# The residual add of a three-pass feed-forward stage, taken from VectorE to GpSimd and joined into one instruction

## The chip, the core and the metric

The kernel runs on one NeuronCore of a Trainium2 chip (trn2). Its engines are TensorE (PE in the profile), VectorE (DVE), ScalarE (ACT), GpSimd (POOL) and SyncE (SP); in this kernel only SyncE issues the large DMAs. The metric is device time in microseconds (us), as the median over several executions; less is better. The median before the change is 2535.55 us.

## The reference, cut to what matters

One inference step of an encoder layer, for a prompt of 1024 tokens and 8 x 16 sample tokens together (1152 tokens), model width 1024, feed-forward width 2816, all in float32. The change lies in the half-step feed-forward that stands at the layer's beginning and again at its end:

```python
def half_ffn(x, g, w_up, w_down):
    a, b = jnp.split(rmsnorm(x, g) @ w_up, 2, axis=-1)
    return x + 0.5 * ((jax.nn.silu(a) * b) @ w_down)

xp = half_ffn(xp, norm_ffn1[l], w_ffn1_up[l], w_ffn1_down[l])   # likewise xs; then attention, mLSTM, mixing
xp = half_ffn(xp, norm_ffn2[l], w_ffn2_up[l], w_ffn2_down[l])
y_prompt = rmsnorm(xp, norm_final)
```

The `x +` in half_ffn is the residual add that the change moves.

## The kernel before

`trunk` runs its phases one after the other: load, `ffn` (tag f1), projection, attention and mLSTM, output mixing, `ffn` (tag f2). Activations lie transposed in SBUF: xT is 128 partitions x 8 blocks of the model width x 1152 tokens.

**Arithmetic.** Every float32 product is made of three passes (`product3`, L517 to L519): each operand is split into a high part that TensorE takes without loss and the low rest. ScalarE writes the high part of a weight piece (`split_hi`), GpSimd the low part by a subtraction (L869). On top, the 2x2 block products are done with 7 products in place of 8 (a Strassen-Winograd scheme), so some operands are sums and differences: `weight_term` (L890) makes those of the weights on VectorE.

**Tiles and steps.** A feed-forward has 22 up tiles (UPS = 22) and then 20 down tiles. I number down tiles by m = n - UPS, 0 to 19. Each has 7 steps q = 0 to 6, and one weight slot per step; `step(n, q)` and `slot_no(n, x)` number them. Down tiles come in five rounds of four (ROUNDS): rounds of 2, 2, 2, 2 and 3 column groups of the hidden activations. A step of the first four rounds is 12 matmuls of 288 columns. The hidden activations (xd, 7 operands a round, 2 or 3 loads of 576 KB each) come from DRAM by `load_operand` (L710).

**The order on each engine.** All engines walk the same list of steps, each with its own waits:
- TensorE (`down`) waits for the low part of its slot (lo_ok), for the operand (xd_in) and for a free PSUM bank (`free_bank`: step 6 waits until the accumulate of step 4 is done).
- VectorE adds each step's result onto xT (`accumulate`, L927), then makes the terms of the next tile: two behind step 3, one behind step 4, one behind step 6 (TERMS_AT).
- ScalarE splits a slot when the slot 4 before it has been used (RING = 4, FREED); GpSimd follows with the low part. So the split of slot (m, 5) comes right after step (m, 1).
- SyncE: `load_raw` (L700) loads the weights of tile m + 2 at step (m, 4). It first waits until GpSimd has made all low parts up to slot (m, 6), since the buffer is one of two. Behind it in the same program stand the operand loads of LOAD_AT and the residual loads of REST_AT.

**The residual.** The input x is stored to r_dram at the beginning, since xT is then used for other things. Its 8 blocks e = 0 to 7 come back, one at a time, into two buffers (`res`, K["acc"]'s place and another): `load_residual` (L719) waits, from e = 2 on, until the block that had the buffer is added. `add_residual` (L952) adds a block on VectorE, in two halves of 576 tokens, at steps 1 and 2 of down tile 5 + e. It waits for the load (y_in) and for all accumulates of the tile before (dn_ev). `accumulate` waits for ra_ok at tiles 8 to 15, whose output block has to hold the residual by then. In feed-forward 2 the same happens with f2's buffers.

Of the kernel before, what the change touches and what calls it, by code (L numbers as in the profile page):

```python
# [20 lines left out]
ALU = mybir.AluOpType  # L21
# [500 lines left out]
def ffn(nc, ctx, M, K, w_up, w_down, gain, xT, xT_at, places, h_dram, r_dram, tag, first, last_io=None):  # L522

    sem = lambda n: ctx.enter_context(nc.semaphore(tag + n))
    UPS, ROUNDS = 2 * NG, ((0, 1), (2, 3), (4, 5), (6, 7), (8, 9, 10))
# [6 lines left out]
    def step(n, q):  # L532
        return 8 * n + q if n < 2 else 16 + 7 * (n - 2) + q

    def slot_no(n, x):
        return 4 * n + x if n < 2 else 8 + 7 * (n - 2) + x
# [36 lines left out]
    for r in range(len(ROUNDS)):  # L573
        for q in range(7):
            at, size = OPERAND[r, q]
            s = max(u[2] for u in used if u[0] < at + size and at < u[0] + u[1])
            LOAD_AT.setdefault(max(s + 1, step(UPS + 4 * r - 4, 3 * q)) if r else s + 1, []).append((r, q, s + 1))
            used.append((at, size, step(UPS + 4 * r + 3, q)))
    REST_AT = {step(UPS + 3 + e, 4): e for e in range(8)}
    ADD_AT = {step(UPS + 5 + e, 1 + t): (e, t) for e in range(8) for t in range(2)}  # L580
    done_groups = lambda r: sum(len(x) for x in ROUNDS[:r + 1])

    with ExitStack() as mem, M.scope():
# [15 lines left out]
        res = [M.at(tag + "res0", [P, N_TOK], K["acc_at"]), M.at(tag + "res1", [P, N_TOK], blk_at)]  # L599
# [12 lines left out]
        y_in = [sem(f"y_in{x}") for x in range(2)]  # L612
# [3 lines left out]
        norm = SplitNorm(nc, sem, K, xT, gain, xs, sums, ta, diag, ps, first)  # L616
# [14 lines left out]
        def part(n, row, col):  # L631
            cols = slice(col * P, (col + 1) * P)
            if n < UPS:
                return raw_of(n)[:, 4 * row:4 * row + 4, cols]
            return raw_of(n)[:, row::2, cols]

        def term(n, i):
            if n < UPS:
                return uts[:, i].rearrange("p (k n) -> p k n", k=4)
            return dts[i][:, 0:len(round_of(n)) * P].rearrange("p (k n) -> p k n", n=P)  # L640

        def source(j):
            n, x = OWNER[j]
            if n < 2:
                return part(n, x // 2, x % 2)
            return term(n, SOURCE[x]) if isinstance(SOURCE[x], int) else part(n, *SOURCE[x])

        def slot(u, d, j):
            n, x = OWNER[j]
            if n < UPS:  # L650
                return u[:, j % RING].rearrange("p (k n) -> p k n", k=4)
            return d[:, (j - U_SLOTS) % RING, 0:len(round_of(n)) * P].rearrange("p (k n) -> p k n", n=P)

        def w_hi(j):
            return slot(uw_hi, dw_hi, j)

        def w_lo(j):
            return slot(uw_lo, dw_lo, j)
# [26 lines left out]
        with nc.Block() as block:  # L685
            @block.sync
            def _(sp):
                def load_up(n):
                    at = (n // 2) * 2 * P + (D_FF if n % 2 else 0)
                    sp.dma_start(raw_of(n), up_v[:, :, at:at + 2 * P]).then_inc(w_in[n % 2], 16)  # L690

                def load_raw(n):
                    sp.wait_ge(lo_ok, slot_no(n - 1, 0))
                    if n < UPS:
                        load_up(n)
                        return
                    if n == UPS + 1:
                        sp.wait_ge(lo_ok, U_SLOTS)
                    gs, p = round_of(n), (n - UPS) % 4
                    sp.dma_start(raw_of(n), dn_v[:, 2 * gs[0]:2 * gs[-1] + 2, 2 * p * P:2 * (p + 1) * P])\  # L700
                        .then_inc(w_in[n % 2], 16)

                def load_operand(r, q, s):
                    sp.wait_ge(mm_ok, s)
                    if r:
                        sp.wait_ge(xd_in[q], 16 * done_groups(r - 1))
                    for x in range(STG):
                        sp.wait_ge(st[x], 16 * len(range(x, 7 * done_groups(r), STG)))
                    for kk, g in enumerate(ROUNDS[r]):
                        sp.dma_start(xd[r, q][:, kk].bitcast(F32), h_dram.ap()[g, q]).then_inc(xd_in[q], 16)  # L710

                def load_residual(e):
                    if e < 2:
                        sp.wait_ge(r_st, 16)
                        sp.wait_ge(pl_ok, 7 * NG)
                    else:
                        sp.wait_ge(ra_ok, 2 * (e - 1))
                    k = 2 * (e % 4) + e // 4
                    sp.dma_start(res[e % 2][:], r_dram.ap()[:, k]).then_inc(y_in[e % 2], 16)  # L719

                def store(g, i):
                    o = 7 * g + i
                    sp.wait_ge(pl_ok, o + 1)
                    sp.dma_start(h_dram.ap()[g, PACK[i]], stg[o % STG][:].bitcast(F32)).then_inc(st[o % STG], 16)

                load_up(0)
                load_up(1)
                sp.dma_start(r_dram.ap(), xT[:]).then_inc(r_st, 16)
                for s in range(STEPS):
                    if s in RAW_AT:  # L730
                        load_raw(RAW_AT[s])
                    for g, i in LO_AT.get(s, ()):
                        store(g, i)
                    for r, q, free in LOAD_AT.get(s, ()):
                        load_operand(r, q, free)
                    if s in REST_AT:
                        load_residual(REST_AT[s])
                if last_io is not None:
                    z.load(sp)
                    z.store(sp)  # L740
# [123 lines left out]

            @block.gpsimd
            def _(pool):
                for j in range(SLOTS):
                    pool.wait_ge(hi_ok, j + 1)
                    nc.gpsimd.tensor_tensor(w_lo(j), source(j), w_hi(j).bitcast(F32), ALU.subtract).then_inc(lo_ok, 1)  # L869

            @block.vector
            def _(dve):
                v = nc.vector
# [34 lines left out]
                def accumulate(n, q):  # L908
                    m = n - UPS
                    i = (0, 0, 2, 1, 1, 2, 3)[q]  # L910
                    before = 7 * m + {1: 1, 4: 4, 5: 3}[q] if q in (1, 4, 5) else \
                        7 * (m - 4) + {0: 2, 2: 6, 3: 5, 6: 7}[q]
                    dve.wait_ge(mm_ok, step(n, q) + 1)
                    if q == 0 and m == 0:
                        dve.wait_ge(lo_ok, U_SLOTS)
                    if q == 0 and m in (2, 3):
                        for x in ((0,), (1, 2))[m - 2]:
                            dve.wait_ge(st[x], 16 * len(range(x, 7 * NG, STG)))
                    if q == 0 and 8 <= m < 16:
                        dve.wait_ge(ra_ok, 2 * (m - 7))  # L920
                    y = pairs(y_block(m, i))
                    if m < 4 and q in (0, 2, 3, 6):
                        v.tensor_scalar(y, chain(n, q), 0.5, None, ALU.mult).then_inc(dn_ev, 1)
                        return
                    if before > 0:
                        dve.wait_ge(dn_ev, before)
                    v.scalar_tensor_tensor(y, chain(n, q), 0.5, y, ALU.mult, ALU.add).then_inc(dn_ev, 1)  # L927

                def evict(n, q):
# [9 lines left out]
                    elif n:  # L939
# [4 lines left out]
                            multiply(n, q, (0, 3, 1)[x], src, x + 1)  # L944
                        if q == 6:
                            multiply(n, q, 2, None)

                def add_residual(e, t):
                    k, tok = 2 * (e % 4) + e // 4, norm.tok(t)
                    dve.wait_ge(y_in[e % 2], 16 * (e // 2 + 1))  # L950
                    dve.wait_ge(dn_ev, 7 * (4 + e + 1))
                    v.tensor_tensor(xT[:, k, tok], xT[:, k, tok], res[e % 2][:, tok], ALU.add).then_inc(ra_ok, 1)  # L952

                def combine(g, which):
                    a11, a12, a21, a22 = (x[:] for x in G[g % 2])
# [27 lines left out]
                def rest(n, q):  # L983
                    s = step(n, q)
                    for g, i in LO_AT.get(s, ()):
                        pack_lo(g, i)
                    if s in COMB_AT:
                        combine(*COMB_AT[s])
                    if s - 1 in SUM_HI_AT:
                        norm.sum_low(dve, SUM_HI_AT[s - 1])  # L990
                    for tile, i in TERMS_AT.get(s, ()):
                        weight_term(tile, i)
                    if s in ADD_AT:
                        add_residual(*ADD_AT[s])
                    if last_io is None and n >= UPS + DOWNS - 4:
                        m = n - (UPS + DOWNS - 4)
                        if m and q < 2:
                            add_square(4 * m - 2 + q)
                        if m and q in (3, 6):
                            add_square(4 * m + (3, 6).index(q))  # L1000
# [2183 lines left out]
```

## Time and profile before

| | |
|---|---|
| median of 3 runs | 2535.55 us (2534.14 to 2538.52) |
| the profiled execution | 2538.52 us |
| its span on the core | 2536.7 us |
| TensorE (PE) busy | 2469.3 us, 97% |
| VectorE (DVE) busy | 1651.9 us, 65% |
| ScalarE (ACT) busy | 992.5 us, 39% |
| GpSimd (POOL) busy | 914.1 us, 36% |
| granted TensorE clock, mean | 0.983 |
| DMA queue of SyncE, share of 16 engines | 41.0% |

The shares are averages over stages with different limits. A busy TensorE isn't yet the bound: what counts is whether it has idle before its instructions, and what ended it. The granted clock is 1.00 at 2.4 GHz and 0.50 at 1.2 GHz. A DMA's row tells when SyncE issued it; from issue to landing is told apart, and ends with the last of its 16 parts.

### The profile page before, as it was taken

The page shows a single profiled execution, that of the slowest core. Times are in us where ns is not written, and L with a number is a line of the kernel's source. Part 1 is how long each engine was busy: PE and PEld are TensorE (multiplying, and loading weights), DVE is VectorE, ACT ScalarE, POOL GpSimd, SP SyncE. Part 2 cuts the span into 40 slices and gives each one's busy share as a digit, 9 for nine tenths or more (in the row PEclk, how much of TensorE's full clock was granted, in tenths as well). Part 3 has the DMA queues.
Part 4 walks back from the last instruction along what each step waited for, and adds up shares of the span by engine and source line. Part 5 has one row for each costly group of instructions (what it writes and reads, how often), then busy time and mean ns, then how long its engine had stood idle before and what let it go on. Part 6 is the DMA issues. An engine that isn't in the chain of part 4 may idle for free. (4 is left out here: it accounts for less than half of the span.)

```text
span 2536.7 us, 43065 instructions
## 1 busy us (share of the span) xinstructions
PE 2469.3 (97%) x16970; PEld 2399.8 (95%) x16970; DVE 1651.9 (65%) x2570; ACT 992.5 (39%) x1875; POOL 914.1 (36%) x739
## 2 busy tenths in 40 slices
PE   7999999999998999999998999998999999999997
PEld 7999999999997989999997888998999999999997
DVE  8776766667765328998645653424867576667864
ACT  5444444422233332212557864323434344432223
POOL 1444444444455111212224103421344444444442
PEclk8999999999998999999998999998999999999998
DMA  5343343497634212112334422333234334487751
GB/s 211 114 149 131 140 149 136 152 360 280 261 133 142 64 54 79 52 52 85 100 90 100 60 58 89 126 108 125 89 136 161 127 136 144 144 320 287 292 190 75
DMA packets 227304, 361.47 MB, mean 142 GB/s; under 512 B 39644, under 2 KB 174872, under 8 KB 226720
## 3 DMA queue, kind: packets, MB, share of 16 engines
q1 hardware_dynamic: 227104, 358.72, 41.0%
q8 instruction: 135, 2.21, 0.4%
q14 instruction: 65, 0.53, 0.1%
HBM read 231.21 MB, written 126.26 MB: 141 GB/s over the span
## 5 line engine op out<-in xcount | busy, mean ns | idle before, releaser
L517 PE MATMUL f1ps<-f1xs_lo,f1w_hi 128*128 128x288 f32 x1248 | 369.0, 296 | 3.7 <-DVE f1xs_lo L417 3.7
L517 PE MATMUL f2ps<-f2xs_lo,f2w_hi 128*128 128x288 f32 x1248 | 368.3, 295 | 3.7 <-DVE f2xs_lo L417 3.7
L519 PE MATMUL f1ps<-f1xs_hi,f1w_hi 128*128 128x288 f32 x1248 | 369.2, 296 | 0.0
L519 PE MATMUL f2ps<-f2xs_hi,f2w_hi 128*128 128x288 f32 x1248 | 368.7, 295 | 0.0
L518 PE MATMUL f1ps<-f1xs_hi,f1w_lo 128*128 128x288 f32 x1248 | 368.6, 295 | 0.0
L518 PE MATMUL f2ps<-f2xs_hi,f2w_lo 128*128 128x288 f32 x1248 | 368.1, 295 | 0.0
L517 PE MATMUL d_ps<-xn_lo,d_w_hi 128*128 128x384 f32 x864 | 298.5, 345 | 6.9 <-POOL xn_lo L297 5.3
L518 PE MATMUL d_ps<-xn_hi,d_w_lo 128*128 128x384 f32 x864 | 293.6, 340 | 0.0
L519 PE MATMUL d_ps<-xn_hi,d_w_hi 128*128 128x384 f32 x864 | 293.5, 340 | 0.0
L517 PEld LDWEIGHTS f1ps<-f1xs_lo,f1w_hi 128*128 128x128 f32 x1248 | 235.1, 188 | 5.1 <-POOL f1w_lo L869 4.1
L517 PEld LDWEIGHTS f2ps<-f2xs_lo,f2w_hi 128*128 128x128 f32 x1248 | 234.7, 188 | 4.7 <-issue 3.9
L518 PEld LDWEIGHTS f1ps<-f1xs_hi,f1w_lo 128*128 128x128 f32 x1248 | 235.1, 188 | 0.1
L519 PEld LDWEIGHTS f1ps<-f1xs_hi,f1w_hi 128*128 128x128 f32 x1248 | 235.2, 188 | 0.0
L519 PEld LDWEIGHTS f2ps<-f2xs_hi,f2w_hi 128*128 128x128 f32 x1248 | 234.8, 188 | 0.0
L518 PEld LDWEIGHTS f2ps<-f2xs_hi,f2w_lo 128*128 128x128 f32 x1248 | 234.7, 188 | 0.1
L1565 POOL TENSOR_TENSOR d_w_lo<-d_raw,d_w_hi 128x1024 fp32r<-128x1024 f32 x36 | 86.4, 2399 | 406.6 <-ACT d_w_hi L1430 406.6
L517 PE MATMUL f1ps<-f1xd,f1dw_hi 128*128 128x288 f32 x616 | 182.7, 297 | 3.4 <-issue 2.8
L517 PE MATMUL f2ps<-f2xd,f2dw_hi 128*128 128x288 f32 x616 | 183.1, 297 | 3.0 <-issue 2.8
L1859 DVE TENSOR_SCALAR_CACHE_REDUCE sel_hits<-DM,sel_cand 128x1024 uint8<-128x1024 f32 (+6 forms) x217 | 184.9, 917 | 1.1
L519 PE MATMUL f2ps<-f2xd,f2dw_hi 128*128 128x288 f32 x616 | 183.2, 297 | 0.0
L518 PE MATMUL f2ps<-f2xd,f2dw_lo 128*128 128x288 f32 x616 | 182.7, 297 | 0.0
L519 PE MATMUL f1ps<-f1xd,f1dw_hi 128*128 128x288 f32 x616 | 182.6, 296 | 0.0
(416 smaller groups left out, 6069.1 us busy)
## 6 DMA issues: line engine op xcount, KB each, us to landing
h_dram<-f1stg SPq DMA_DIRECT2D x77, 576.0 KB, 3.3
f1xd<-h_dram SPq DMA_DIRECT2D x77, 576.0 KB, 8.0
h_dram<-f2stg SPq DMA_DIRECT2D x77, 576.0 KB, 3.3
f2xd<-h_dram SPq DMA_DIRECT2D x77, 576.0 KB, 8.1
f1raw<-in_w_ffn_up SPq DMA_DIRECT2D x22, 1024.0 KB, 6.4
f2raw<-in_w_ffn_up SPq DMA_DIRECT2D x22, 1024.0 KB, 6.4
d_raw<-in_w_in SPq DMA_DIRECT2D x35, 512.0 KB, 5.1
p_dram<-stage SPq DMA_DIRECT2D x24, 576.0 KB, 3.4
```

The lines of the kernel that those rows point to most:

```text
L517: nc.tensor.matmul(out, w_hi, x_lo, start=first, stop=False, skip_group_check=onto)
L518: nc.tensor.matmul(out, w_lo, x_hi, start=False, stop=False, skip_group_check=onto)
L519: return nc.tensor.matmul(out, w_hi, x_hi, start=False, stop=final, skip_group_check=onto)
L1565: nc.gpsimd.tensor_tensor(w_lo[:, n0 % 2], raw[:, n0 % 2], w_hi[:, n0 % 2].bitcast(F32), ALU.subtract).then_inc(lo_ok, 1)
L1859: v.tensor_scalar(hits[:, off:off + L], views[j], limit, None, ALU.is_ge, ALU.add, accum_out=cnt[:, j:j + 1]).then_inc(cnt_ok, 1)
```

## The change

The residual add leaves VectorE. GpSimd now adds a block in one instruction of 1152 tokens, right behind the low part of slot 5 of down tile 5 + e. The residual's load moves in SyncE's program from step (3 + e, 4) to step (5 + e, 3), written as `step(UPS + 4 + e, 10)`. The counts of ra_ok are halved, since there is one add in place of two.

```diff
--- before.py
+++ after.py
@@ -576,8 +576,8 @@
             s = max(u[2] for u in used if u[0] < at + size and at < u[0] + u[1])
             LOAD_AT.setdefault(max(s + 1, step(UPS + 4 * r - 4, 3 * q)) if r else s + 1, []).append((r, q, s + 1))
             used.append((at, size, step(UPS + 4 * r + 3, q)))
-    REST_AT = {step(UPS + 3 + e, 4): e for e in range(8)}
-    ADD_AT = {step(UPS + 5 + e, 1 + t): (e, t) for e in range(8) for t in range(2)}
+    REST_AT = {step(UPS + 4 + e, 10): e for e in range(8)}
+    ADD_AT = {slot_no(UPS + 5 + e, 5): e for e in range(8)}
     done_groups = lambda r: sum(len(x) for x in ROUNDS[:r + 1])
 
     with ExitStack() as mem, M.scope():
@@ -714,7 +714,7 @@
                         sp.wait_ge(r_st, 16)
                         sp.wait_ge(pl_ok, 7 * NG)
                     else:
-                        sp.wait_ge(ra_ok, 2 * (e - 1))
+                        sp.wait_ge(ra_ok, e - 1)
                     k = 2 * (e % 4) + e // 4
                     sp.dma_start(res[e % 2][:], r_dram.ap()[:, k]).then_inc(y_in[e % 2], 16)
 
@@ -864,9 +864,17 @@
 
             @block.gpsimd
             def _(pool):
+                def add_residual(e):
+                    k = 2 * (e % 4) + e // 4
+                    pool.wait_ge(y_in[e % 2], 16 * (e // 2 + 1))
+                    pool.wait_ge(dn_ev, 7 * (4 + e + 1))
+                    nc.gpsimd.tensor_tensor(xT[:, k], xT[:, k], res[e % 2][:], ALU.add).then_inc(ra_ok, 1)
+
                 for j in range(SLOTS):
                     pool.wait_ge(hi_ok, j + 1)
                     nc.gpsimd.tensor_tensor(w_lo(j), source(j), w_hi(j).bitcast(F32), ALU.subtract).then_inc(lo_ok, 1)
+                    if j in ADD_AT:
+                        add_residual(ADD_AT[j])
 
             @block.vector
             def _(dve):
@@ -917,7 +925,7 @@
                         for x in ((0,), (1, 2))[m - 2]:
                             dve.wait_ge(st[x], 16 * len(range(x, 7 * NG, STG)))
                     if q == 0 and 8 <= m < 16:
-                        dve.wait_ge(ra_ok, 2 * (m - 7))
+                        dve.wait_ge(ra_ok, m - 7)
                     y = pairs(y_block(m, i))
                     if m < 4 and q in (0, 2, 3, 6):
                         v.tensor_scalar(y, chain(n, q), 0.5, None, ALU.mult).then_inc(dn_ev, 1)
@@ -945,12 +953,6 @@
                         if q == 6:
                             multiply(n, q, 2, None)
 
-                def add_residual(e, t):
-                    k, tok = 2 * (e % 4) + e // 4, norm.tok(t)
-                    dve.wait_ge(y_in[e % 2], 16 * (e // 2 + 1))
-                    dve.wait_ge(dn_ev, 7 * (4 + e + 1))
-                    v.tensor_tensor(xT[:, k, tok], xT[:, k, tok], res[e % 2][:, tok], ALU.add).then_inc(ra_ok, 1)
-
                 def combine(g, which):
                     a11, a12, a21, a22 = (x[:] for x in G[g % 2])
                     if which == 0:
@@ -990,8 +992,6 @@
                         norm.sum_low(dve, SUM_HI_AT[s - 1])
                     for tile, i in TERMS_AT.get(s, ()):
                         weight_term(tile, i)
-                    if s in ADD_AT:
-                        add_residual(*ADD_AT[s])
                     if last_io is None and n >= UPS + DOWNS - 4:
                         m = n - (UPS + DOWNS - 4)
                         if m and q < 2:
```

How this moves the instructions, at three places. The names: f1res_286 and f1res_287 are the two residual buffers, f1draw the raw down weights, f1xd_326 and so on the operands of the next round, f1dts the weight terms, f1dw_hi and f1dw_lo a slot's high and low part, f1ps PSUM.

SyncE around down tiles 4 and 5 of feed-forward 1, before (-) and after (+):

```order
 L700 DMA f1draw<-in_w_ffn_down 128x4x256 [waits f1lo_ok]
-L719 DMA f1res_287<-r_dram 128x1152 [waits f1pl_ok,f1r_st]
 L710 DMA f1xd_326<-h_dram 128x1152 [waits f1st1,f1st0,f1st2,f1xd_in2,f1mm_ok]
 L710 DMA f1xd_326<-h_dram 128x1152
 L710 DMA f1xd_327<-h_dram 128x1152 [waits f1st1,f1st0,f1st2,f1xd_in3,f1mm_ok]
 L710 DMA f1xd_327<-h_dram 128x1152
-L700 DMA f1draw<-in_w_ffn_down 128x4x256 [waits f1lo_ok]
-L719 DMA f1res_286<-r_dram 128x1152 [waits f1ra_ok]
+L719 DMA f1res_286<-r_dram 128x1152 [waits f1pl_ok,f1r_st]
+L700 DMA f1draw<-in_w_ffn_down 128x4x256 [waits f1lo_ok]
```

The first row is the weight issue of tile 4. Before, block 1 (f1res_287) stands right behind it, ahead of the operand loads; after, block 0 (f1res_286) stands there, behind four operand loads and right ahead of the next weight issue.

GpSimd in down tile 5 of feed-forward 1, after (L869 is L875 in the changed file, the new add is L871):

```order
L875 TENSOR_TENSOR f1dw_lo<-f1dts_270,f1dw_hi 128x256 [waits f1hi_ok]
L875 TENSOR_TENSOR f1dw_lo<-f1draw,f1dw_hi 128x256 [waits f1hi_ok]
L871 TENSOR_TENSOR xT<-xT,f1res_286 128x1152 [waits f1dn_ev,f1y_in0]
L875 TENSOR_TENSOR f1dw_lo<-f1dts_271,f1dw_hi 128x256 [waits f1hi_ok]
L875 TENSOR_TENSOR f1dw_lo<-f1draw,f1dw_hi 128x256 [waits f1hi_ok] x2
```

The L871 row is new; before, the low parts of slots 4, 5, 6 and of the next tile's slots 0 and 1 stand in the same order without it.

VectorE in the same tile, before:

```order
L927 SCALAR_TENSOR_TENSOR xT<-f1ps,xT 128x576 [waits f1dn_ev,f1mm_ok] x2
L952 TENSOR_TENSOR xT<-xT,f1res_286 128x576 [waits f1dn_ev,f1y_in0]
L927 SCALAR_TENSOR_TENSOR xT<-f1ps,xT 128x576 [waits f1dn_ev,f1mm_ok]
L952 TENSOR_TENSOR xT<-xT,f1res_286 128x576 [waits f1dn_ev,f1y_in0]
L927 SCALAR_TENSOR_TENSOR xT<-f1ps,xT 128x576 [waits f1dn_ev,f1mm_ok]
L890 TENSOR_TENSOR f1dts_268<-f1draw 128x256 [waits f1lo_ok,f1w_in0]
L890 TENSOR_TENSOR f1dts_269<-f1draw,f1dts_268 128x256 [waits f1t_ok,f1lo_ok,f1w_in0]
```

After the change the two L952 rows are gone and the rest stands as it did.

## Rows read from the trace of the kernel before

**Rows 1.** TensorE's groups, 589 to 679 us (last three: busy us, mean ns, idle before).
```profile
L517 PE MATMUL f1ps<-f1xd,f1dw_hi 128*128 128x288 f32 x226 | 66.9, 296 | 0.0
```

**Rows 2.** VectorE's timeline in tile 5 (first: start us, duration us; last: idle before).
```profile
592.41 0.76 DVE L927 SCALAR_TENSOR_TENSOR xT<-f1ps,xT 128x576 f32<-128x576 f32 x1 [0.83 <-PE f1ps L519]
...
596.52 0.64 DVE L890 TENSOR_TENSOR f1dts<-f1draw 128x256 f32<-128x256 f32 x1
...
597.64 0.75 DVE L927 SCALAR_TENSOR_TENSOR xT<-f1ps,xT 128x576 f32<-128x576 f32 x1
```

**Rows 3.** The residual add's line (count, duration min/median/max, first and last start).
```profile
L952 DVE TENSOR_TENSOR xT<-xT,f1res x16: 1025/1134/1234, 593.1 to 673.2; 128x576 f32<-128x576 f32 x16
```

**Rows 4.** SyncE's DMA issues, from windows of the timeline.
```profile
584.19 0.38 SPq L700 DMA_DIRECT2D f1draw<-in_w_ffn_down  x1
...
586.63 0.43 SPq L710 DMA_DIRECT2D f1xd<-h_dram  x1
...
595.35 0.38 SPq L700 DMA_DIRECT2D f1draw<-in_w_ffn_down  x1
...
598.01 0.46 SPq L710 DMA_DIRECT2D f1xd<-h_dram  x1
...
606.53 0.38 SPq L700 DMA_DIRECT2D f1draw<-in_w_ffn_down  x1
...
607.98 0.51 SPq L719 DMA_DIRECT2D f1res<-r_dram  x1
...
640.05 0.38 SPq L700 DMA_DIRECT2D f1draw<-in_w_ffn_down  x1
...
642.48 0.44 SPq L710 DMA_DIRECT2D f1xd<-h_dram  x1
...
662.43 0.38 SPq L700 DMA_DIRECT2D f1draw<-in_w_ffn_down  x1
...
665.49 0.44 SPq L710 DMA_DIRECT2D f1xd<-h_dram  x1
```

**Rows 5.** GpSimd's timeline, the splits of slots 5 and 6 of tile 5.
```profile
592.96 0.74 POOL L869 TENSOR_TENSOR f1dw_lo<-f1draw,f1dw_hi 128x256 fp32r<-128x256 f32 x1 [0.83 <-ACT f1dw_hi L751]
...
594.58 0.75 POOL L869 TENSOR_TENSOR f1dw_lo<-f1dts,f1dw_hi 128x256 fp32r<-128x256 f32 x1 [0.88 <-ACT f1dw_hi L751]
```

**Rows 6.** SyncE's waits, 584 to 680 us (waited for: total, times, longest).
```profile
SPq L700 <- POOL f1dw_lo L869: 74.9, 9, 9.2
```

**Rows 7.** GpSimd's other tensor_tensor instructions, two lines.
```profile
L1589 POOL TENSOR_TENSOR m_wb<-m_wb,causal_p_sb x8: 1277/1286/2274, 1185.0 to 1301.3; 128x512 f32<-128x512 f32 x8
...
L1565 POOL TENSOR_TENSOR d_w_lo<-d_raw,d_w_hi x36: 2353/2402/2416, 788.6 to 1314.5; 128x1024 fp32r<-128x1024 f32 x36
```

**Rows 8.** Landing of the issues of 586.63, 598.01, 607.98, 642.48, 665.49 (last: us).
```profile
f1xd<-h_dram SPq DMA_DIRECT2D x1, 576.0 KB, 9.5
...
f1xd<-h_dram SPq DMA_DIRECT2D x1, 576.0 KB, 10.3
...
f1res<-r_dram SPq DMA_DIRECT2D x1, 576.0 KB, 7.2
...
f1xd<-h_dram SPq DMA_DIRECT2D x1, 576.0 KB, 8.9
...
f1xd<-h_dram SPq DMA_DIRECT2D x1, 576.0 KB, 10.5
```

**Rows 9.** Windows: busy PE, PEld, DVE, ACT, POOL; clock, DMA share, GB/s.
```profile
593.00:594.00 1.00, 1.00 (x10) 1.00 (x9) 1.00 (x2) 0.00 (x0) 0.70 (x1) 1.00 1.02 419
```

**Rows 10.** Windows, same columns, two stretches at a lower clock.
```profile
2266.40:2272.40 6.00, 6.00 (x25) 6.00 (x26) 5.32 (x8) 2.10 (x4) 2.91 (x3) 0.50 1.02 406
...
1345.00:1354.00 9.00, 7.54 (x36) 7.17 (x35) 3.86 (x19) 7.37 (x21) 8.47 (x8) 0.50 0.71 178
```

**Rows 11.** GpSimd and VectorE at 708 us.
```profile
708.04 1.44 POOL L869 TENSOR_TENSOR f1dw_lo<-f1draw,f1dw_hi 128x384 fp32r<-128x384 f32 x1 [0.94 <-ACT f1dw_hi L751]
...
708.73 1.16 DVE L890 TENSOR_TENSOR f1dts<-f1draw,f1dts 128x384 f32<-128x384 f32 x1
```

## The prediction

> **What bounds the kernel now.** I read the page's chain of waits first: it runs along TensorE's product3 lines, and TensorE is busy for 97% of the span. Then the groups of TensorE instructions in the stretch of feed-forward 1 that the change touches: between 589 and 679 us the matmuls have 0.0 us of idle before them [rows 1]. In this stretch a lighter VectorE can give nothing back; only what makes TensorE wait moves the time. So I read the timelines of VectorE, GpSimd and the DMA issues over one down tile, to find what is late next.
>
> I count tiles as m = n - UPS, 7 steps each. The weight issues of three tiles stand at 584.19, 595.35 and 606.53 [rows 4]: 11.17 us a tile, 1.60 a step. The accumulate of step 1 of tile 5 starts at 592.41 [rows 2], 0.06 behind its step's end; so the tile starts at 592.35 - 3.2 = 589.15 and its step 6 at 598.75.
>
> **What VectorE gives up.** 16 adds of 1.13 us in each feed-forward [rows 3], 18 us of its time. No TensorE idle stands behind them [rows 1], so the term is 0; below zero it could go by 0.1 us a tile at best (a rival). The Trainium skill's page "Perfetto Trace Analysis", section "Optimizing Scalar/DVE Operations", says that offloading a saturated VectorE may make sense; by that rule there is a gain, and that rival is where it belongs.
>
> **What GpSimd takes on.** 8 adds of 128x1152 f32 in each feed-forward; the trace has none. An f32 add of 512 columns takes 1.286 us and a subtraction of 1024 takes 2.402 [rows 7]: 2.18 ns a column between them, so 2.68 for 1152 columns; the 512 row times 2.25 gives 2.89. I take 2.7 (the 1024 row is nearest), bounds 2.6 and 2.9. GpSimd's split of slot 5 ends at 592.96 + 0.74 = 593.70, that of slot 6 is at 594.58 to 595.33 [rows 5], and TensorE needs slot 6 at 598.75. An add that began at once would move the split's end to 593.75 + 2.7 + 0.04 + 0.75 = 597.2: 1.5 us early, no cost. But it doesn't begin at once. It waits for y_in, and behind it in GpSimd's queue stand all later weight splits.
>
> **When the residual block lands.** SyncE gets to a tile's weight issue when GpSimd's split is done: it waited for that 9 times, 74.9 us in total [rows 6], and 595.35 is right behind the split's end at 595.33. In the changed order the residual is issued one tile later, behind the operand loads, last of the burst: for block 0 it is weights (584.19), 4 operand loads, residual. The burst moves the same bytes as now, where the residual stands ahead of the operands; so its last landing now tells when the residual will be there. The last operand load is issued at 586.63 and lands 9.5 later [rows 4, 8]: L = 11.9 us from the weight issue. The next four-load burst, 598.01 + 10.3, gives 12.9, and the one of 640.05, 642.48 + 8.9, gives 11.4 [rows 4, 8]. I take L = 12.0. During the burst the DMA engines are full (share 1.02, 419 GB/s) [rows 9]. Where the residual already stands behind 2 operand loads it is issued at 607.98 and lands 7.2 later: L = 8.6. With 6 operand loads and no residual the last lands at 665.49 + 10.5, 13.6 behind 662.43 [rows 4, 8]; one more transfer of 576 KB at 419 GB/s adds 1.4: L = 15.0.
>
> GpSimd comes to its wait at 593.70, 9.5 after the weight issue. Block 0, at 596.1, is 2.4 late, as any block behind 4 loads; the one behind 6 is 5.5 late, those behind 2 are in time if the queue has not slipped before.
>
> **The loop that this closes.** Let R be the landing of a block. The add ends at R + 0.05 + 2.7, the split of slot 6 at 0.04 + 0.74 after that, and TensorE's step 6 starts at R + 3.6. SyncE issues the next weight load only behind that split, so at R + 3.6 too, and the next residual is last of the burst that begins there: it lands at R + 3.6 + L. The period is 15.6 us with four loads, 12.2 with two, 18.6 with six, against a tile of 11.17. TensorE runs dry in every tile, and slips further in each.
> - From R0 = 596.1 seven periods follow: blocks 1, 3, 4 and 5 behind four loads, 2 and 6 behind two, 7 behind six. 7 x 3.6 + 4 x 12.0 + 2 x 8.6 + 15.0 = 105.4, so R7 = 701.5, and step 6 of tile 12 starts at 705.1. Now it starts at 598.75 + 7 x 11.17 = 676.9. Late by 28.2.
> - Feed-forward 2 has the same order and the same shapes: 28.2 again. Sum 56.4. Behind tile 12 TensorE has no idle in which to make it up.
>
> **The clock.** TensorE would wait 15.6 - 11.2 = 4.4 us in a four-load tile and 7.4 in the six-load one. Behind a wait in feed-forward 2 the granted clock is 0.50, that is 1.2 GHz, for 6.0 us with 25 matmuls, 0.24 each against 0.13 at 2.4 GHz (a step of 1.60 has 12); elsewhere it is 0.50 for 9 us on end [rows 10]. A stretch of 6 to 9 us at half clock loses 3 to 4.5, about the 4.4 that TensorE would wait again anyway. So inside the loop, where DMA and GpSimd set the pace, it costs nearly nothing; it is paid behind the last wait and in the two-load tiles, which have 1.0 to spare. I take 4.5 per feed-forward, bounds 0 and 9: 9 in all.
>
> **The port that VectorE and GpSimd share.** A VectorE subtraction with both inputs in SBUF began at 708.73 while a GpSimd split ran (708.04 to 709.48), and ended at 709.89, 0.41 behind the split [rows 11]: it stood still until then. So an add of 2.7 us that is running when the next tile's terms are due (596.52 now, step 4's accumulate behind them at 597.64 [rows 2]) would hold back that accumulate, and with it step 6. In the loop the add begins 10.4 us into the tile and the terms are due at 7.1, so they are done: price 0. In tile 5 R0 comes 7.0 into the tile; step 6 then starts at R + 4.65, 1 us once, swallowed by the next wait.
> The Trainium skill's "SBUF — State Buffer", section "SBUF: two separate sides", has it that whichever of the two starts first keeps the pair for its whole instruction while the other blocks. It speaks against this change even where the residual is in time, and is a rival below.
>
> **Sum.** The profiled execution took 2538.5 (its span 2536.7 and 1.8 around it), 3.0 above the median of the runs. 2538.5 + 56.4 + 9 = 2604; from the median 2535.55 it is 2601, and that is what I predict.
>
> **Rivals.**
> - Late, but not in a loop. If the bursts followed TensorE and not the delayed split, each four-load tile (5 with block 0) would cost 2.0 (step 6 at 7.0 + 4.65 into the tile instead of 9.6), the six-load one 4, the others 0: 14 per feed-forward, 2564. Against it: SyncE's waits for GpSimd [rows 6]. Chance 0.08.
> - Not slower. The mechanism: the burst's last transfer lands within 9.5 us of the weight issue, so that each add begins at once, with 1.5 us left; that point decides. For it: step 4's accumulate ends 0.36 ahead of the step that needs it (597.64 + 0.75 against 598.75 [rows 2]), so VectorE is close, and lighter it might save 0.1 a tile: 2534 to 2536. Against it: the shortest four-load burst above ends 11.4 behind its weight issue [rows 4, 8]. Chance 0.04.
> - In time, but the port costs: the terms stand still until the split behind the add ends (597.2), step 4's accumulate ends near 599.2 and step 6 starts 0.5 late, 16 times: 2544. Against it: the same landing. Chance 0.03.
> - The clock stays down. At 0.50 throughout, a tile takes 12 x 7 x 0.24 = 20.2 us and TensorE is its own bound: 9 more in 8 tiles, twice, 2680. For it: a wait comes in every tile. Against it: TensorE works most of the time between them, and the clock came back while it did. Chance 0.08.
> - The forecast has 0.77. Its own range: 2583 (L = 11.4 and no clock term) to 2622 (add 2.9, L 0.4 longer, clock 9 in each).
>
> A measurement of this kernel tells some 0.2%, 5 us, from no change. Slower by more: 0.77 + 0.08 + 0.08 + 0.03 = 0.96; same 0.03; faster 0.01. As range I give 2580 to 2625, which leaves out most of the rivals.
>
> **What would show it.** After: GpSimd adds of about 2.7 us with idle before them of 2 us in tile 5 and up to 6 later, ended by the residual's landing; weight issues of tiles 5 to 11 some 15.6 apart, 12.2 twice and 18.6 once; TensorE idle ahead of step 6, about 28 us in each feed-forward, ended by GpSimd's split. Wrong would be residuals that land ahead of the operand loads, no GpSimd idle before the adds, or weight issues that keep 11.2 us.

## The result, and the profile after

The changed kernel takes 2596.07 us (median of 4 runs, 2594.3 to 2600.3) against 2535.72 us for the kernel before (here the median of 4 runs): 60.4 us more, a ratio of 1.024 with a 95% interval of 1.0222 to 1.0257. The prediction was 2601 us, with 2580 to 2625 as its range.

The page of the changed kernel, part 1 and part 4 (busy us, share, instructions; then the chain by engine and by line):

```profile
PE 2482.4 (96%) x16970; PEld 2411.0 (93%) x16970; DVE 1638.4 (63%) x2538; ACT 991.7 (38%) x1875; POOL 956.5 (37%) x755
...
PE 26%; DMA 3%; POOL 1%; DVE 1%; SPq 1%; issue 0%; ACT 0%; DVEq 0%; ACTq 0%
PE f2ps L517 8%; PE f2ps L519 8%; PE f2ps L518 8%; DMA f2res<-r_dram 3%; POOL xT L871 1%; SPq L710 0%; POOL f2dw_lo L875 0%; DVE z_res L511 0%; PE f2ps L482 0%; ACT z_junk L491 0%; DVE f2ta L402 0%; PE f2ps L370 0%; PE f2ps L395 0%; DVE f2x
```

TensorE has the same 16970 matmuls as before, for which it is busy 2482.4 us in place of 2469.3, and the chain of waits now has the landing of f2res (3%), GpSimd's add (1%) and SyncE's issues in it. Before, there was nothing but TensorE above 1%.

Who waited for whom in feed-forward 1, 584 to 735 us of the changed kernel (waited for: total us, times, longest), and the same for SyncE:

```profile
POOL xT L871 <- DMA f1res<-r_dram: 30.4, 8, 8.4
...
PE f1ps L517 <- POOL f1dw_lo L875: 16.4, 5, 6.7
PE f1ps L517 <- DVE xT L935: 4.4, 3, 2.1
...
SPq L700 <- POOL f1dw_lo L875: 121.1, 11, 13.5
```

The first row is the wait that the change has made: GpSimd stood 30.4 us in all, 8 times, until a residual block landed. The second and third are TensorE's idle behind it, 20.8 us where there was none [rows 1]. The last row answers to [rows 6]: SyncE's weight issues wait for GpSimd's split as they did, but longest 13.5 us in place of 9.2.

The loop stands in SyncE's timeline. Weight issues (L700) and residual issues (L719) of feed-forward 1:

```profile
585.18 0.38 SPq L700 DMA_DIRECT2D f1draw<-in_w_ffn_down  x1
...
587.67 0.37 SPq L719 DMA_DIRECT2D f1res<-r_dram  x1
...
600.74 0.38 SPq L700 DMA_DIRECT2D f1draw<-in_w_ffn_down  x1
...
603.57 0.39 SPq L719 DMA_DIRECT2D f1res<-r_dram  x1
...
616.27 0.38 SPq L700 DMA_DIRECT2D f1draw<-in_w_ffn_down  x1
...
628.69 0.38 SPq L700 DMA_DIRECT2D f1draw<-in_w_ffn_down  x1
...
704.65 0.38 SPq L700 DMA_DIRECT2D f1draw<-in_w_ffn_down  x1
```

They answer to [rows 4]. The first four weight issues are 15.56, 15.53 and 12.42 us apart, where they were 11.17 apart before; eight such intervals take 704.65 - 585.18 = 119.5 us in place of 89.4. The landing of the two residuals issued at 587.67 and 603.57 (last column: us from issue):

```profile
f1res<-r_dram SPq DMA_DIRECT2D x1, 576.0 KB, 9.4
...
f1res<-r_dram SPq DMA_DIRECT2D x1, 576.0 KB, 9.3
```

So they land 11.9 and 12.1 us behind their weight issue. GpSimd and VectorE around these two landings (start us, duration us; last: idle before):

```profile
597.16 2.68 POOL L871 TENSOR_TENSOR xT<-xT,f1res 128x1152 f32<-128x1152 f32 x1 [2.49 <-DMA f1res<-r_dram]
597.25 2.88 DVE L898 TENSOR_TENSOR f1dts<-f1draw 128x256 f32<-128x256 f32 x1
...
611.64 0.76 DVE L935 SCALAR_TENSOR_TENSOR xT<-f1ps,xT 128x576 f32<-128x576 f32 x1
...
612.95 2.61 POOL L871 TENSOR_TENSOR xT<-xT,f1res 128x1152 f32<-128x1152 f32 x1 [4.81 <-DMA f1res<-r_dram]
...
618.82 0.76 DVE L935 SCALAR_TENSOR_TENSOR xT<-f1ps,xT 128x576 f32<-128x576 f32 x1 [4.84 <-PE f1ps L519]
```

The add of tile 5 waits 2.49 us for its DMA, that of tile 6 4.81 us. The next weight issue stands 3.6 us behind the first landing (597.1 to 600.74) and 3.4 behind the second (612.9 to 616.27), and opens the burst at whose end the next residual lands.

### The profile page after: what moved, and what is told of

Same layout as the page of the kernel before. It is cut to its first block and busy times, and to the rows that moved or that the text cites. A ratio compares the mean times of both kernels' runs of the same rounds, so it can differ in the third digit from the quotient of the medians.

```text
span 2595.0 us, 43033 instructions
## 1 busy us (share of the span) xinstructions
PE 2482.4 (96%) x16970; PEld 2411.0 (93%) x16970; DVE 1638.4 (63%) x2538; ACT 991.7 (38%) x1875; POOL 956.5 (37%) x755
## 5 line engine op out<-in xcount | busy, mean ns | idle before, releaser
L517 PE MATMUL f2ps<-f2xd,f2dw_hi 128*128 128x288 f32 x616 | 188.0, 305 | 24.2 <-POOL f2dw_lo L875 15.8
L517 PE MATMUL f1ps<-f1xd,f1dw_hi 128*128 128x288 f32 x616 | 186.2, 302 | 25.8 <-POOL f1dw_lo L875 16.4
L519 PE MATMUL f2ps<-f2xd,f2dw_hi 128*128 128x288 f32 x616 | 186.7, 303 | 0.0
L519 PE MATMUL f1ps<-f1xd,f1dw_hi 128*128 128x288 f32 x616 | 185.4, 301 | 0.0
```

Source lines behind the costliest of these rows:

```text
L517: nc.tensor.matmul(out, w_hi, x_lo, start=first, stop=False, skip_group_check=onto)
L519: return nc.tensor.matmul(out, w_hi, x_hi, start=False, stop=final, skip_group_check=onto)
```

## The experiments

Every run is told beside runs of the kernel before on the same chip (median 2537.15 us for experiments 1, 3, 4 and 5, and 2536.69 us for 2, 6, 7 and 8). All edits are on the changed kernel, unless something else is said.

**1. The load ahead of the operand loads.** It tells whether the place in the burst is the cause, with the add left on GpSimd.

```diff
-    REST_AT = {step(UPS + 4 + e, 10): e for e in range(8)}
+    REST_AT = {step(UPS + 4 + e, 4): e for e in range(8)}
```

> The changed kernel with one edit: each residual load stays in the burst of the change, but stands right behind the weight load and ahead of the operand loads (step (4+e,4) in place of (5+e,3)). GpSimd's add stays where the change put it. Loop theory (the add waits for the last transfer of the burst, and the next burst waits for the split behind the add): the residual lands about 4.5 us behind the weight issue, GpSimd needs it at 9.5, so all 60 us go: 2533 to 2539, and GpSimd has no idle before the adds. Rival (an add of 2.7 us on GpSimd costs by itself, by the shared port or by the late weight split): 8 to 25 us remain, 2544 to 2560. The port alone: the add ends about 596.4 on the clock of the trace before, terms wait 0.1 us for it; from the changed kernel's tile 7, where step 6 starts 1.97 us behind the add's end, I expect step 6 0.3 us in time.

Measured: 2539.8 us, ratio 1.0011 (1.0002 to 1.0019). 57.7 of 60.4 us are gone. What was left shows in the waits of 584 to 700 us:

```profile
POOL xT L871 <- DMA f1res<-r_dram: 2.6, 2, 2.2
...
PE f1ps L517 <- DVE xT L935: 1.8, 1, 1.8
```

Two adds still wait for their load, 0.4 us in tile 7 and 2.2 in tile 11, and TensorE stands 1.8 us behind the second. They are those of blocks 2 and 6, which at this place stand behind two operand loads. In feed-forward 2 the same two wait, 2.0 and 1.2 us.

**2. The load where it was before, one tile earlier.**

```diff
-    REST_AT = {step(UPS + 4 + e, 10): e for e in range(8)}
+    REST_AT = {step(UPS + 3 + e, 4): e for e in range(8)}
```

> The changed kernel with the residual loads put back where they stood before the change, one tile earlier and ahead of the operand loads; the add on GpSimd as in the change. The run with the load first in the change's own burst kept 2.7 us, with one wait of GpSimd of about 2 us in each feed-forward, for block 6, which stands behind 2 operand loads there. If that wait is the rest, it goes here: 2534 to 2539, the ratio to before 0.9985 to 1.0010. If the add on GpSimd itself costs the rest: 2539 to 2541.

Measured: 2535.72 us, ratio 0.9995 (0.9987 to 1.0004). TensorE's group of 589 to 679 us is as in [rows 1]:

```profile
L517 PE MATMUL f1ps<-f1xd,f1dw_hi 128*128 128x288 f32 x227 | 67.3, 297 | 0.0
```

So the rest was those waits, and an add of 2.7 us on GpSimd costs nothing at this place as long as its data are there: the loss comes only where the add waits for its load. In tile 5 (GpSimd, then VectorE):

```profile
592.70 2.68 POOL L871 TENSOR_TENSOR xT<-xT,f1res 128x1152 f32<-128x1152 f32 x1
595.33 0.99 POOL L875 TENSOR_TENSOR f1dw_lo<-f1dts,f1dw_hi 128x256 fp32r<-128x256 f32 x1
...
595.31 0.42 DVE L898 TENSOR_TENSOR f1dts<-f1draw 128x256 f32<-128x256 f32 x1
```

The add begins right behind the split of slot 5, with no idle, and is over at 595.38, as VectorE's first term comes (0.42, its time alone). The split behind the add takes 0.99 in place of 0.74: the term, which ran at its usual length, seems to have had the port first.

**3. The add one tile later, the load left where the change put it.** It tells whether the late load hurts by itself.

```diff
-    ADD_AT = {slot_no(UPS + 5 + e, 5): e for e in range(8)}
+    ADD_AT = {slot_no(UPS + 6 + e, 5): e for e in range(8)}
```

> The changed kernel with one edit: GpSimd adds block e one tile later (behind slot 5 of tile 6+e); loads as in the change, last of the burst. Loop theory: each block has landed 11 us ahead of its add, so GpSimd never waits for it: 2533 to 2539. Rival (the late load hurts by itself, for example by what it does to the burst): some of the 60 us stay.

Measured: 2536.32 us, ratio 0.9996 (0.9987 to 1.0005). A load at the end of the burst is harmless by itself; it takes an engine that waits for it.

**4. The late load under VectorE's adds.** The edit is on the kernel before. It tells whether the late load costs the same whichever engine waits.

```diff
-    REST_AT = {step(UPS + 3 + e, 4): e for e in range(8)}
+    REST_AT = {step(UPS + 4 + e, 10): e for e in range(8)}
```

> The kernel before with one edit: the residual loads at the change's place, last of each burst; the adds stay on VectorE in two halves. Loop theory: VectorE is late by about 3 us in a four-load tile and TensorE slips, but the weight issue does not wait for VectorE's add, so the slip gives the next block its time back and nothing adds up: every second four-load tile 2.9, the six-load one 6, about 14 per feed-forward, 2555 to 2572. Rival (the late load alone costs it, whichever engine adds): 2590 to 2600.

Measured: 2570.9 us, ratio 1.0131 (1.0115 to 1.0146): 33.8 us, a little over half of the change's loss. VectorE's wait in feed-forward 1 and the weight issues of tiles 5 to 8:

```profile
DVE xT L952 <- DMA f1res<-r_dram: 13.9, 4, 6.0
...
596.23 0.38 SPq L700 DMA_DIRECT2D f1draw<-in_w_ffn_down  x1
...
610.38 0.38 SPq L700 DMA_DIRECT2D f1draw<-in_w_ffn_down  x1
...
621.57 0.38 SPq L700 DMA_DIRECT2D f1draw<-in_w_ffn_down  x1
...
632.76 0.38 SPq L700 DMA_DIRECT2D f1draw<-in_w_ffn_down  x1
```

VectorE waits for the DMA with 4 of the 8 blocks, 13.9 us. After a stall (14.15 us from 596.23 to 610.38) the next two issues are 11.19 apart, the pace of the kernel before: the weight issue waits for GpSimd's split, which here stands behind no add, so a slip gives the next block its time back. That is the loop's other side.

**5. The add behind slot 6, the load last of the burst.** It takes the add out of the way of the weight issue and leaves the rest.

```diff
-    ADD_AT = {slot_no(UPS + 5 + e, 5): e for e in range(8)}
+    ADD_AT = {slot_no(UPS + 5 + e, 6): e for e in range(8)}
```

> The changed kernel with one edit: the add stands behind the split of slot 6 in place of slot 5, so the weight issue, which waits for that split, is free of the add, and with it the loop is cut; loads last of the burst. The add then runs from 6.3 us or later into the tile to 9.0, just when VectorE's terms are due (7.1). If the shared port holds VectorE back until the add ends, step 6 starts about 1.97 us behind the add's end, 10.9 in place of 9.6: 1.3 to 2 us a tile, 8 tiles, twice, 2555 to 2570. If the port costs nothing, only the lateness counts, which the next slots' slack takes: 2534 to 2542. If the loop were not what cost the time: near 2596.

Measured: 2562.85 us, ratio 1.01 (1.0086 to 1.0113), 25.7 us. Waits of 584 to 700 us, and two weight issues:

```profile
PE f1ps L517 <- DVE xT L935: 8.0, 6, 2.1
POOL xT L871 <- DMA f1res<-r_dram: 3.2, 2, 2.3
...
621.99 0.38 SPq L700 DMA_DIRECT2D f1draw<-in_w_ffn_down  x1
...
634.54 0.38 SPq L700 DMA_DIRECT2D f1draw<-in_w_ffn_down  x1
```

GpSimd's wait for the DMA is down from 30.4 to 3.2 us, so the loop is cut; but here a tile takes 12.55 us and not 11.17. Most of TensorE's idle is now ended by VectorE.

**6 and 7. The same place, with no late load: the add whole, and in halves.** Experiment 5 mixes two things, some lateness and the shared port. Here the load is ahead of the operand loads (as in experiment 1), the add behind slot 6; in the second of the two kernels it is split into 576 tokens behind slot 6 and 576 behind the next tile's slot 0, and the counts of ra_ok are doubled again (not shown below).

```diff
-    REST_AT = {step(UPS + 4 + e, 10): e for e in range(8)}
-    ADD_AT = {slot_no(UPS + 5 + e, 5): e for e in range(8)}
+    REST_AT = {step(UPS + 4 + e, 4): e for e in range(8)}
+    ADD_AT = {slot_no(UPS + 5 + e, 6): e for e in range(8)}                                  # whole
+    ADD_AT = {slot_no(UPS + 5 + e, 6) + t: (e, t) for e in range(8) for t in range(2)}      # halves
...
-                    nc.gpsimd.tensor_tensor(xT[:, k], xT[:, k], res[e % 2][:], ALU.add).then_inc(ra_ok, 1)
+                    tok = norm.tok(t)                                                        # halves
+                    nc.gpsimd.tensor_tensor(xT[:, k, tok], xT[:, k, tok], res[e % 2][:, tok], ALU.add).then_inc(ra_ok, 1)
```

> The changed kernel with two edits: the add behind the split of slot 6, and each residual load ahead of the operand loads in its burst. So no add waits for its load. The whole add then runs from 6.3 to 9.0 us into the tile. Port theory: VectorE's terms, due at 7.1, stand still until its end, step 6 starts 1.2 to 1.4 us late, 16 times: 2554 to 2560. Rival (the earlier run with the add behind slot 6 lost its time by late loads): 2536 to 2541.

> As the run with the add behind slot 6 and the load first, but the add in two halves of 576 tokens, one behind slot 6 and one behind the next tile's slot 0. Port theory: the first half ends at 7.7 us into the tile and hands the port over to the terms, so step 4's accumulate is in time and the loss goes though GpSimd does more work: 2536 to 2543. Rival (any add at this place costs what it takes on GpSimd, since the later splits come late): 2554 to 2560 or above.

Measured: whole 2558.15 us, ratio 1.0078 (1.0065 to 1.0092); in halves 2537.49 us, ratio 1.0001 (0.9992 to 1.0011). GpSimd and VectorE in one tile with the whole add:

```profile
622.49 2.67 POOL L871 TENSOR_TENSOR xT<-xT,f1res 128x1152 f32<-128x1152 f32 x1
622.81 0.76 DVE L935 SCALAR_TENSOR_TENSOR xT<-f1ps,xT 128x576 f32<-128x576 f32 x1 [0.84 <-PE f1ps L519]
623.48 1.97 DVE L898 TENSOR_TENSOR f1dts<-f1draw 128x256 f32<-128x256 f32 x1
...
625.58 0.74 DVE L898 TENSOR_TENSOR f1dts<-f1draw,f1dts 128x256 f32<-128x256 f32 x1
626.24 0.74 DVE L935 SCALAR_TENSOR_TENSOR xT<-f1ps,xT 128x576 f32<-128x576 f32 x1
```

The term begins at 623.48 and ends at 625.45, 0.29 behind the add's end at 625.16, though it needs 0.41 alone: it stood still for 1.6 us. The accumulate at 622.81, which has one input in PSUM and one in SBUF, ran beside the same add in its usual 0.76 us. The second term then stands behind the split that came first (0.74 in place of 0.43), step 4's accumulate ends at 626.98, and TensorE's step 6, due at 625.95, starts at 627.13. In halves GpSimd spends more in total:

```profile
L872 POOL TENSOR_TENSOR xT<-xT,f1res x16: 1426/1518/1607, 595.7 to 677.1; 128x576 f32<-128x576 f32 x16
...
L517 PE MATMUL f1ps<-f1xd,f1dw_hi 128*128 128x288 f32 x223 | 66.5, 298 | 0.0
```

16 adds of 1.52 us, and TensorE has no idle. So the 21.5 us don't come of the time that GpSimd spends on adds. They come of the length of the one instruction that runs when VectorE's terms are due: with the whole add TensorE's step 6 waits 1.1 to 1.2 us in each of the 8 tiles, 9.5 us in feed-forward 1, and starts 0.10 to 0.15 behind the end of step 4's accumulate. Of the 25.7 us of experiment 5, 4.2 are then left for lateness.

**8. Half of the add.** The changed kernel, where GpSimd adds the first 576 tokens of each block only; the residual of the other 576 is left out of the result.

```diff
-                    nc.gpsimd.tensor_tensor(xT[:, k], xT[:, k], res[e % 2][:], ALU.add).then_inc(ra_ok, 1)
+                    tok = norm.tok(0)
+                    nc.gpsimd.tensor_tensor(xT[:, k, tok], xT[:, k, tok], res[e % 2][:, tok], ALU.add).then_inc(ra_ok, 1)
```

> The changed kernel, but GpSimd adds only the first 576 of a block's 1152 tokens (the residual of the other half is left out of the result). The load is whole and stands where the change put it. The add takes about 1.4 us in place of 2.68. Loop theory: the add is a link of the loop, so each period is 1.3 us shorter, 16 of them: 20 us back, 2572 to 2580. Rival (the wait for the residual sets the time and the add behind it is hidden, or the loss is a fixed one): 2592 to 2597.

Measured: 2574.61 us, ratio 1.0143 (1.0129 to 1.0157): 37.9 us over the kernel before, 22.5 less than the change. The add's line, and GpSimd's wait:

```profile
L872 POOL TENSOR_TENSOR xT<-xT,f1res x8: 1396/1414/1498, 596.2 to 690.1; 128x576 f32<-128x576 f32 x8
...
POOL xT L872 <- DMA f1res<-r_dram: 31.1, 8, 7.3
```

The add is 2.68 - 1.41 = 1.27 us shorter; 16 times that is 20.3. The wait for the DMA stays (31.1 us, 30.4 in the changed kernel). The 22.5 us that came back are near the 20.3: a microsecond in GpSimd's part of the loop is paid 16 times.

No run beats both kernels: experiments 2, 3 and the halves are the same as the kernel before within their intervals, and in the stretch of [rows 1] there is no TensorE idle left to win.

## Why the prediction was right, and where its terms were off

**The bound.** That VectorE's 18 us were worth nothing was right: with the load back in its place the adds are gone from VectorE, and the time is the same (experiment 2). The rule of the Trainium skill's page "Perfetto Trace Analysis", section "Optimizing Scalar/DVE Operations", from which the prediction draws a gain, speaks of a saturated VectorE, and the section itself doubts an offload from VectorE to GpSimd; VectorE was busy for 65% of the span, and no gain came.

**The add.** Forecast 2.7 us. The rows (count, min/median/max ns):

```profile
L871 POOL TENSOR_TENSOR xT<-xT,f1res x8: 2607/2680/2881, 597.2 to 701.3; 128x1152 f32<-128x1152 f32 x8
L871 POOL TENSOR_TENSOR xT<-xT,f2res x8: 2608/2644/2762, 2353.4 to 2460.7; 128x1152 f32<-128x1152 f32 x8
```

2.68 and 2.64: the slope between the 512 and the 1024 row was the right way, not the 512 row times 2.25.

**The landing and the loop.** R0 was to come 11.9 us behind the weight issue and did so, to 0.1. The link of 3.6 us from a landing to the next weight issue measured 3.4 to 3.8. The four-load bursts were taken as 12.0 and came out shorter, 11.6 in the mean of the eight after block 0 (10.6 to 13.5); the two-load ones were taken as 8.6 and came out longer, 8.8 twice and 9.7 and 10.4; the six-load ones, 15.0 by the bandwidth of [rows 9], measured 14.7 and 15.7. Over both feed-forwards these misses cancel, by luck. TensorE's step 6 of tile 12 in feed-forward 1, before and after, and its waits in feed-forward 2:

```profile
676.85 0.30 PE L517 MATMUL f1ps<-f1xd,f1dw_hi 128*128 128x288 f32 x1
...
704.67 0.61 PE L517 MATMUL f1ps<-f1xd,f1dw_hi 128*128 128x288 f32 x1 [6.68 <-POOL f1dw_lo L875]
...
PE f2ps L517 <- POOL f2dw_lo L875: 15.8, 4, 6.6
PE f2ps L517 <- DVE xT L935: 5.4, 4, 2.1
```

Counted from the weight issue of tile 4 (584.19 and 585.18) step 6 is 26.8 us late, and in feed-forward 2 in the same way 30.0: 56.8 together against 56.4 forecast. But TensorE's idle is 20.8 and 21.2 us and not the 28 that the prediction named as a sign; the other 6.0 and 8.8 us of the lateness are mostly TensorE's own work at half clock (next paragraph). GpSimd's longest wait was 8.4 us, not 6. Experiment 3 shows that the lateness needs a waiting engine, experiment 4 that it adds up only where the wait holds back the next burst, and experiment 8 that the add is a link of it.

**The clock: the term that was mis-sized.** Forecast 9 us behind the last waits and in the two-load tiles. A stretch inside the loop, then the stretch behind the last wait of feed-forward 1, and of feed-forward 2 (columns as in [rows 9]):

```profile
644.60:647.90 3.30, 3.30 (x16) 3.30 (x15) 1.58 (x2) 0.42 (x1) 1.24 (x2) 0.50 1.04 384
...
704.70:709.40 4.70, 4.70 (x20) 4.70 (x20) 1.44 (x2) 0.42 (x1) 2.70 (x4) 0.50 0.78 282
...
2464.00:2467.30 3.30, 3.28 (x14) 3.28 (x15) 0.00 (x0) 0.00 (x0) 2.03 (x3) 0.50 0.63 225
2467.30:2472.00 4.70, 4.70 (x37) 4.70 (x37) 3.11 (x4) 1.25 (x3) 2.20 (x3) 1.00 1.00 404
```

4.7 us with 20 matmuls and 3.3 with 14 at 0.50, where 2.4 GHz would have needed 2.7 and 1.9: 2.0 + 1.4 = 3.4 us. The step that failed is the length: I took 6 to 9 us at half clock from rows behind other waits, and part of the slow time, 2.1 us in feed-forward 1 and 3.6 in feed-forward 2, fell into the wait itself. The granted clock was 0.50 for three further stretches of 3.4 us inside the loop of feed-forward 1, as in the first row (16 matmuls in 3.3 us), and four in feed-forward 2; the next wait was shorter by it, and the pace stayed that of the landings, as forecast. 56.8 + 3.4 = 60.2, where the medians differ by 60.4. The two profiled spans, from which the 60.2 are read, differ by 2595.0 - 2536.7 = 58.3 only, so some 2 us outside these terms went the other way, and that 60.2 comes so near to 60.4 is in part chance. The prediction is too high by about the 5.6 us that the clock term was.

**The port.** Forecast: of no account in the loop, since the terms are done before the add begins, and 1 us once in tile 5. This was partly wrong. Tile 5 went as forecast (597.25, 2.88 us for a term of 0.41), and in tile 6 the terms were done first. But the 10.4 us into the tile at which the add was to begin hold behind a period of 15.6 only; behind the two-load period of 12.2 the same sum gives 7.0, ahead of the terms at 7.1. In tile 7 the add was ahead of the terms, and in tile 10, where the landing came early, ahead of the second one (2.90 us for 0.43): with tile 5, 3 of TensorE's 8 waits in feed-forward 1 were ended by VectorE, 4.4 us, and 4 of 8 in feed-forward 2. It hardly moved the sum: the next weight issue stood 3.6 us behind the landing in these three tiles too. What the port costs where no load is late is experiment 6: 21.5 us. The Trainium skill's rule in "SBUF — State Buffer", section "SBUF: two separate sides", that the one that starts first keeps the pair for its whole instruction, is borne out there: 1.6 us of standing still for a 0.41 us term.

**The rivals.** "In time, but the port costs" priced an add at the change's place at 0.5 us a tile. Experiment 2 had the data in time and cost nothing: the add ended as the first term came, and the term was not held back by GpSimd's next split. "Late, but not in a loop" named experiment 4's kind of loss, 28 us forecast and 33.8 measured. Experiment 5's 25.7 us are near it by chance, since 21.5 of them are the port's. The not-slower case would have needed landings in time, which experiments 1 and 2 had to build. The upper end of the forecast's own range, 2622, is added up from the profiled execution, while the lower end and the 2601 go from the median; from the median it is some 2619.

## What to carry to other kernels

When a load is moved later, ask what stands ahead of it in its queue, and count its landing from the burst's first issue, not from its own. When work is given to an idle engine, look at what its queue holds behind the new wait: if the next burst is released by something behind it, lateness returns each time round instead of being paid once. And put a long GpSimd instruction where VectorE has no work with two SBUF inputs due, or cut it in two.

## What the runs showed of the hardware that was not expected

In the rows of this case, when a GpSimd instruction ends for which VectorE stands waiting, VectorE's instruction is over 0.28 to 0.29 us later, as if it came first, although GpSimd has its next one ready: so in all 16 adds of experiment 6 with the whole add, and in 9 of the changed kernel's 16. The two then seem to take turns. In tile 5 of the changed kernel the split behind the add takes 0.93 us in place of 0.74, and the two after it:

```profile
599.78 0.93 POOL L875 TENSOR_TENSOR f1dw_lo<-f1dts,f1dw_hi 128x256 fp32r<-128x256 f32 x1
...
600.27 0.73 DVE L898 TENSOR_TENSOR f1dts<-f1draw,f1dts 128x256 f32<-128x256 f32 x1
...
600.68 1.59 POOL L875 TENSOR_TENSOR f1dw_lo<-f1draw,f1dw_hi 128x256 fp32r<-128x256 f32 x2
```

By these rows a VectorE instruction waits for the GpSimd instruction that is running, and not for all that stand in GpSimd's queue. With the add's end just as the terms come (experiment 2) this fits the add being free at the change's place when its data are there; no run takes the turn-taking away to test it.
